# Last feed-forward network: two jobs on unnormalised input, the root's table loaded early, and products without use in two waits

## What was changed

In the last layer, ScalarE writes xg = x times the gain of the last norm, chunk by chunk, beside the squares. `gap` returns after its first sums; the sums of the new x are interleaved chunk by chunk with the first job of `up(0)`, and both jobs of its first slot read xg. The second slot's jobs read h as before. VectorE multiplies the bank of the first two jobs by the reciprocal root once they are done, and ScalarE waits for that. Twelve products of ones with the identity go to bank 1 ahead of `up(0)` in the last layer, and seven to bank 3 ahead of `turn_p(0)` in both layers; no one reads them. `y_squares` begins with a square root of one column, which loads the root's table, before it waits for the first bank.

```diff
@@ -326,6 +326,8 @@
         cat2, yb2 = A(8704, KC, T), A(6656, KC, T)
         ca = A(8704, 2, 4, T)
         fT = A(10752, 2, 2, T)
+        xg = A(12800, KC, T)
+        warm = S(1)
 
 
         ld_first, ld_par, ld_cst, ld_x, ld_mem, ld_dft, ld_sgu, out_done = [
@@ -1146,6 +1148,11 @@
                         pe.wait_ge(xp_ok, k // 2)
                     mm(bank(3, T), ones, sq[:, c, :], c == 0, c == KC - 1, xs_ps if c == KC - 1 else None)
 
+            def idle_products(b, n):
+
+                for _ in range(n):
+                    mm(bank(b, P), ones, ident)
+
             def out_proj(k, src, chunk_ready):
 
                 for n in range(4):
@@ -1164,8 +1171,9 @@
                 if l < LAYERS:
                     mem_kv(l, fill[0])
                 sums(k)
-                if l < LAYERS:
-                    mem_kv(l, fill[1])
+                if l == LAYERS:
+                    return
+                mem_kv(l, fill[1])
                 sums(k + 1)
                 if l < LAYERS:
                     mem_kv(l, fill[2])
@@ -1254,9 +1262,11 @@
                 def turn_p(u):
 
                     g, q = 16 * l + u, u % 2
-                    pe.wait_ge(p_ok, g + 1)
                     if g:
                         pe.wait_ge(pt_ev, g)
+                    if u == 0:
+                        idle_products(3, 7)
+                    pe.wait_ge(p_ok, g + 1)
                     for kt in range(TT):
                         for t in range(TT):
                             mm(bank(3, TT, T)[:, kt, t * P:t * P + P], Pb[q][:, t, kt * P:kt * P + P], ident,
@@ -1388,19 +1398,27 @@
 
                 def up(i):
                     f = FFN_PAIRS * l + i
+                    ahead = i == 0 and l + 1 == LAYERS
                     if i == 0:
                         pe.wait_ge(late_ev, ljobs[0])
                     if f >= 2:
                         pe.wait_ge(f_ok, f - 1)
+                    if ahead:
+                        idle_products(1, 12)
                     for w in range(2):
                         s = arrive()
+                        src = xg if ahead and w == 0 else h
                         for half in range(2):
                             for c in range(KC):
                                 last = c == KC - 1
-                                if i == 0 and w == 0 and half == 0:
+                                if ahead and w + half == 0:
+                                    pe.wait_ge(xq_ok, 8 * (n0 + 4) + c + 1)
+                                elif i == 0 and half == 0 and w == int(ahead):
                                     pe.wait_ge(hc_ok, h0 + 16 + c + 1)
-                                mm(bank(2 * (i % 2) + w, 2, T)[:, half, :], wA(s, c, half), h[:, c, :], c == 0, last,
-                                   up_ps if last and half and w else None)
+                                mm(bank(2 * (i % 2) + w, 2, T)[:, half, :], wA(s, c, half), src[:, c, :], c == 0, last,
+                                   up_ps if last and half and (w or ahead) else None)
+                                if ahead and w + half == 0:
+                                    mm(bank(3, T), ones, sq[:, c, :], c == 0, last, xs_ps if last else None)
                         release()
 
                 def down(i):
@@ -1754,10 +1772,12 @@
                     b = late_take()
                     late_out(km[:, j, :] if j < 8 else vm[:, j % 2, (j // 2 - 4) * T:(j // 2 - 3) * T], bank(b, T))
 
-            def x_squares(x_at):
+            def x_squares(x_at, g=None):
 
                 for c in range(KC):
                     act.wait_ge(xc_ok, x_at + c + 1)
+                    if g is not None:
+                        nc.scalar.mul(xg[:, c, :], xT[:, c, :], g[:, c:c + 1])
                     A_(sq[:, c, :], xT[:, c, :], ACT.Square).then_inc(xq_ok, 1)
 
             def x_root(k):
@@ -1767,6 +1787,7 @@
 
             def y_squares(m, y, g):
 
+                A_(warm, C("ones")[:, 0:1], ACT.Sqrt)
                 for n in range(4):
                     act.wait_ge(y_sum, 4 * m + n + 1)
                     A_(sq[:, 2 * n:2 * n + 2, :], bank(4 + n, 2, T), ACT.Square).then_inc(xq_ok, 2)
@@ -1781,7 +1802,7 @@
                 x_root(k)
                 if l < LAYERS:
                     evac_kv(l, 1)
-                x_squares(x_at)
+                x_squares(x_at, PR(f"ffn_pre{l - 1}") if l == LAYERS else None)
                 if l < LAYERS:
                     evac_kv(l, KV_GAP[1] - 1)
                 x_root(k + 1)
@@ -1939,7 +1960,9 @@
                 for i in range(FFN_PAIRS):
                     f = FFN_PAIRS * l + i
                     q = i % 2
-                    act.wait_ge(up_ps, f + 1)
+                    act.wait_ge(up_ps, f + 1 + l // (LAYERS - 1))
+                    if i == 0 and l + 1 == LAYERS:
+                        act.wait_ge(hc_ok, 24 * LAYERS + 1)
                     for k in range(4):
                         ch = 2 * i + k % 2 + 22 * (k // 2)
                         a = A_(ca[:, q, k, :], bank(2 * q + k // 2, 2, T)[:, k % 2, :], ACT.Identity,
@@ -2494,6 +2517,9 @@
                     normalize(u)
                 add_scaled(yb2, n0 + 3, 3 * l + 1)
                 scaled(h, n0 + 4, PR(f"ffn_pre{l}"), hc_ok)
+                if l + 1 == LAYERS:
+                    dve.wait_ge(up_ps, FFN_PAIRS * l + 1)
+                    tt(bank(0, 2, T), bank(0, 2, T), over(rs[:, 0:T], [P, 2, T])).then_inc(hc_ok, 1)
                 fw = PR(f"fconv{l}", 3, 44)
                 for i_ in range(FFN_PAIRS):
                     f = FFN_PAIRS * l + i_
```

## The program it belongs to

```python
def rms_norm(x, g):
    xf = x.astype(jnp.float32)
    y = xf * lax.rsqrt(jnp.mean(xf * xf, axis=-1, keepdims=True) + EPS)
    return (y * g.astype(jnp.float32)).astype(x.dtype)
...
def conv_ffn(h, w_up, conv_w, conv_b, w_down):
    a = h @ w_up
    a = lax.conv_general_dilated(
        a, conv_w[:, None, :], window_strides=(1,),
        padding=((CONV_WIDTH // 2, CONV_WIDTH // 2),),
        dimension_numbers=('NWC', 'WIO', 'NWC'),
        feature_group_count=2 * D_FF) + conv_b
    g, u = jnp.split(a, 2, axis=-1)
    return (jax.nn.gelu(g, approximate=True) * u) @ w_down
...
    for l in range(DEPTH_2):
        ...
        x = x + rms_norm(mix, mix_post_g[l])
        h = rms_norm(x, mem_pre_g[l])
        mem_n = rms_norm(mem, mem_kv_g[l])
        x = x + rms_norm(memory_cross_attention(h, mem_n, mem_w_q[l], mem_w_kv[l], mem_w_o[l]), mem_post_g[l])
        h = rms_norm(x, ffn_pre_g[l])
        x = x + rms_norm(conv_ffn(h, ffn_w_up[l], ffn_conv_w[l], ffn_conv_b[l], ffn_w_down[l]), ffn_post_g[l])
```

## Where the time went without the edit

| What | us |
|---|---|
| median of 3 runs (lowest, highest) | 1911.46 (1905.4, 1913.5) |
| the profiled execution: its time, its span | 1911.13, 1909.3 |
| TensorE busy, share of the span | 1805.6, 95% |
| VectorE busy, ScalarE busy | 522.8, 428.6 |
| mean granted TensorE clock | 0.974 |
| 8 products of 128x256 at full clock (chain, at 1515.87) | 3.46 |
| end of the very last sums' products | 1898.26 |
| the last table load; the last root starts | 1897.29 to 1898.57; 1898.58 |

### Profiler output for the unedited kernel

One profiled execution on the slowest core, in us unless ns is written; L12 is line 12 of the kernel. 1 busy time (PEld: TensorE's weight loads), 2 busy tenths in 40 slices (PEclk: granted clock), 3 DMA queues, 4 the chain that ended last, 5 costly groups with the idle time before them and its releaser, 6 DMA issues.

```text
span 1909.3 us, 25012 instructions
## 1 busy us (share of the span) xinstructions
PE 1805.6 (95%) x10346; PEld 1402.3 (73%) x10346; DVE 522.8 (27%) x1141; ACT 428.6 (22%) x925; POOL 89.7 (5%) x84
## 2 busy tenths in 40 slices
PE   6969898899999999999999999999999999899997
PEld 3665676666666666678678888888887688788886
DVE  3779441400000000022431212121134312212113
ACT  2532221111011010121452221111214522211112
POOL 0251000100000000010000100000000000000000
PEclk9889899899999999999999999999999999899999
DMA  9101178299999999973323333444433133234420
GB/s 397 44 22 67 65 273 344 91 398 423 421 422 422 421 422 422 422 315 138 114 85 117 125 111 134 153 154 154 154 138 132 45 132 111 88 135 153 153 89 22
DMA packets 53645, 383.32 MB, mean 201 GB/s; under 512 B 6208, under 2 KB 6336, under 8 KB 7360
## 3 DMA queue, kind: packets, MB, share of 16 engines
q1 hardware_dynamic: 52272, 376.97, 50.5%
q10 hardware_dynamic: 1296, 5.24, 0.7%
HBM read 381.14 MB, written 1.05 MB: 200 GB/s over the span
## 4 chain that ended last, share of the span: by engine, by line
PE 87%; DVE 9%; ACT 3%; issue 1%; DMA 1%; ACTq 0%; DVEq 0%
PE ps L589 84%; DVE arena L1975 3%; PE ps L587 2%; DVE ring L1969 1%; DVE arena L1969 1%; PE ps L646 1%; DVE arena L1972 1%; DMA ipos<-in_pos 1%; ACT arena L1733 1%; DVE small L2442 0%; DVE ring L2108 0%; DVE arena L1983 0%; DVE arena L2340 0%; ACT L1468 0%; ACT arena L1841 0%
## 5 line engine op out<-in xcount | busy, mean ns | idle before, releaser
L589 PE MATMUL ps<-arena,ring 128*128 128x256 f32 (+2 forms) x3680 | 828.8, 387 | 9.0 <-DVE arena L1975 3.8
L589 PEld LDWEIGHTS ps<-arena,ring 128*128 128x128 f32 x3680 | 693.9, 192 | 134.9 <-issue 42.0
L589 PE MATMUL ps<-ring,arena 128*64 128x256 f32 (+4 forms) x3168 | 486.9, 419 | 0.0
L589 PEld LDWEIGHTS ps<-ring,arena 128*64 128x64 f32 (+1 forms) x3168 | 294.8, 148 | 175.6 <-issue 87.9
L589 PE MATMUL ps<-arena 128*128 128x128 f32 (+5 forms) x1256 | 202.8, 322 | 6.6 <-DVE rounds_i L2296 1.8
L589 PEld LDWEIGHTS ps<-arena 128*128 128x128 f32 (+3 forms) x1256 | 166.9, 189 | 38.3 <-issue 23.6
L1975 DVE SCALAR_TENSOR_TENSOR arena<-ps,par,arena 128x255 f32<-128x255 f32 (+1 forms) x178 | 74.3, 479 | 337.0 <-ACT arena L1945 335.5
L589 PE MATMUL ps<-ring 128*128 128x256 f32 (+2 forms) x896 | 114.4, 299 | 8.6 <-DVE ring L2126 7.8
L589 PEld LDWEIGHTS ps<-ring 128*128 128x128 f32 (+2 forms) x896 | 97.4, 161 | 22.0 <-issue 9.9
L1945 ACT ACTIVATE arena<-ps,par 128x256 f32<-128x256 f32 x88 | 42.5, 564 | 313.4 <-PE ps L589 313.4
L587 PE MATMUL ps<-cst,arena 128*128 128x128 f32 (+1 forms) x400 | 63.7, 296 | 38.5 <-DVE arena L1969 18.7
(11 more groups left out here) (177 smaller groups left out, 861.3 us busy)
## 6 DMA issues: line engine op xcount, KB each, us to landing
ring<-in_stream SPq DMA_DIRECT2D x358, 1024.0 KB, 10.6
arena<-in_xc ACTq DMA_DIRECT2D x1, 1024.0 KB, 5.3
xT<-in_xc ACTq DMA_DIRECT2D x1, 1024.0 KB, 9.0
arena<-in_mem ACTq DMA_DIRECT2D x1, 1024.0 KB, 4.7
out_y<-xT ACTq DMA_DIRECT2D x2, 512.0 KB, 2.6
ring<-in_dft ACTq DMA_DIRECT2D x1, 512.0 KB, 7.8
arena<-in_sguw ACTq DMA_DIRECT2D x2, 256.0 KB, 2.6
par<-in_par SPq DMA_DIRECT2D x1, 511.5 KB, 24.2
```

The costliest lines, as they stand in the source:

```text
L589: i = nc.tensor.matmul(out, lhsT, rhs, start=start, stop=stop, skip_group_check=skip)
```

## Measured

New time over old: 0.998, so close to no change.

The kernel with the change takes 1905.96 us (median of 20 runs, 1898.4 to 1908.62) against 1908.74 us (20 runs, 1903.41 to 1913.7) for the kernel before. The ratio is 0.998, 95% interval 0.9971 to 0.9989: 3.8 us less by the ratio (2.1 to 5.5 by its interval) and 2.8 between the medians. Measured a second time the ratio was 0.996 (0.9947 to 0.9974): 7.6 us less by the ratio, 5.7 between the medians (1905.62 against 1911.31). The forecast was 11.9 us less. The profiled execution took 1906.2 us.

What follows compares the result with a forecast made beforehand. TensorE was taken to bound the kernel where the change acts. The gains 8.2 (network's start) + 3.4 (softmax waits) + 0.3 (last root) = 11.9 us gave 1899.5 us, range 1894.5 to 1906.0.

Steps and rivals of the forecast that it cites:

- The bound: Whole kernel: TensorE bounds it where the change acts, with idles of 4.66 and 2.87 us before the last feed-forward network.
- The network's start: Start of the last feed-forward network: 24 products end at 1673.3 against 1681.56, 8.2 us less; second idle gone.
- The seven products: Wait before each layer's first transposed softmax tile: seven products (1.5 us) should keep the clock, 2 x 1.7 = 3.4 us.
- The early table load: Root starts 0.84 us earlier at the last network's start; the very last root could start 0.3 us earlier.
- The other four places: The other table loads lie under filler products and give nothing.
- The twelve products: Idle before the last network: about 0.22 us each, 2.6 in all; if they hold the clock, eight chunks cost 6.9 us.
- The prediction's case of no gain: Idle products fail to hold the clock: 16 interleaved products cost 6.9 us more, 3.4 stay lost; 1.6 us remain, 1909.9 us.

## Review

### Why the prediction was right in its direction and wrong in its size

**The bound: right.** TensorE limits the kernel, and what was to be had lay in the waits in front of the last feed-forward network, which have no filler work.

**The network's start: right in mechanism, and too large as a difference.** The prediction had the first two jobs on unnormalised input, together with the early table load and the twelve products, take 8.2 us off. After the change this stretch, from the start of the last sums' products to ScalarE's first read, took 23.91 or 23.92 us in every one of the five profiles of kernels that have all three pieces. Before it took 31.85 us in the profile that the prediction used: 7.9 us less. But a second profile of the unchanged kernel has 28.85 us: with the same waits of 4.66 and 2.87 us the clock was low only once instead of twice. The gain is thus 4.9 to 7.9 us, and the prediction took one profile of before, its slow outcome, for the typical one. The change removes this difference as well: behind a remaining wait of 1.65 us the granted clock stayed at 1.00, the upper of its two levels (2.4 GHz).

**The seven products: wrong.** The prediction said that the wait of 2.26 us at the first softmax tile of each layer makes the clock fall, and that seven products in it would save 2 x 1.7 = 3.4 us. They did fill the wait (0.71 us left), and the clock behind it stayed up, but it fell at the fifth tile, 29 us later, behind a wait of 1.94 us (clock 0.64 and 0.79 over two stretches of 3 us, where the first profile before has 1.00). The attentions took 83.68 and 70.61 us, against 83.55 and 70.64. The step that failed is the reading of a low clock behind a wait as a fixed price of that wait. It is the outcome of one execution: a second profile of the unchanged kernel has the clock at 1.00 behind the same waits of 2.27 us in both layers, and low behind those of 1.85 us at the fifth tile (0.59 and 0.50 over 3 us), with attentions of 83.56 and 70.42 us. Each attention pays for a low stretch, 1.5 to 1.8 us, at one of the two waits (in one case of ten at both), so filling the first alone saves nothing. Over the five profiles in which the first wait is unfilled, two layers each, the clock fell behind it in four cases of ten; in the five in which it is filled and the fifth is not, it fell at the fifth tile in all ten. With everything but the seven products kept, the ratios were 0.9963 and 0.9973, not worse than the full change's 0.998 and 0.996. With seven products at the fifth tile too, both drops were gone (81.93 and 69.15 us, ratio 0.9952), but in that profile the clock fell instead ahead of each attention, among products of 128x32 with no wait in front, and the 3.2 us came back; whether the two fills pay on average is not shown. The Trainium skill, in TensorE: Matmul & The Clock Gate, Part 1, says of a kernel's first products that the number of slow ones changes from run to run with the moment at which the kernel starts. The traces here have such a change in the middle of a kernel: the same code at full clock in one profile and low in another.

**The early table load: priced too low at one place, by one profile.** The prediction gave it 0.84 us at the network's start and 0.3 us at the end. With the early load and the seven products left out the network's start took 26.31 us instead of 23.91 (without the seven alone it stayed 23.91): about 0.8 us directly, and 1.6 us with the clock low behind a wait of 2.47 instead of 1.65 us. That is one profile; the kernel's time does not show it (ratio 0.9975). At the end it gave 0.26 us between the profiles of before and after, but this stretch varies by 0.4 us among kernels that all have it. The other four places gave nothing, as forecast. The load itself takes 1.28 us in the profile before, from 1651.31 to 1652.59. The Trainium skill, in ScalarE: Activation LUTs, What ACT_TABLE_LOAD costs, gives about 1283 ns for it, which agrees, and a drain of about 1380 ns on top. That drain does not show here, and the measurement decides: the load begins 0.02 us behind the last eviction and the root 0.02 us behind the load.

```profile
1650.46 0.83 ACT L1774 ACTIVATE arena<-ps,par 128x256 f32<-128x256 f32 x2
...
1652.61 0.38 ACT L1468 ACTIVATE arena<-ps 128x256 f32<-128x256 f32 x1
```

**The twelve products: right, and smaller.** Without them the wait is 4.33 us, the clock falls to 0.57 over the next 4 us, and the start takes 25.34 us: they are worth 1.4 us in that profile, and nothing that the time shows (ratio 0.998 without them, 0.998 and 0.996 with them). The prediction's case of no gain had the clock at half for all 16 interleaved products, 6.9 us more; even without the twelve products it was back at 1.00 after 4 us.

**The whole.** The main cause of the measured 3.8 us (7.6 us the second time) is the rebuilt start of the last network: left alone, without the seven products and the early load, it takes 4.8 us off (ratio 0.9975, 0.9963 to 0.9986). Of the 11.9 us forecast, 3.4 never came, because each attention pays for a low stretch with or without the seven products, and up to 3.0 were a slow outcome of the profile before. What is left of the network's start and the end, 4.9 to 7.9 plus 0.3, overlaps the intervals of the two measurements (2.1 to 5.5 and 5.0 to 10.1 us). That 1905.96 us still lies in the stated range, at its edge, is partly luck: the forecast counted from 1911.46 us, the median of three runs, and twenty gave 1908.74.

What stays open: the seven products put alone into the kernel before made it slower, 1911.85 us (ratio 1.0012, 1.0 to 1.0024) and 1914.55 us (1.002, 1.0008 to 1.0031), while the unchanged kernel against itself gave 0.9994. The loss is of the clock: the mean granted clock of the twelve runs was 0.9718, against 0.9739 in the twelve of the unchanged kernel beside them, an estimated 4.1 us (1 less the clock, times the span) of the 5.2 us between the mean times. In the two profiles of it the attentions are as long as before; the network's start is at its slow 31.95 us both times, and the experts begin at 429.12 and 429.34 us against 424.58 and 426.92. Whether the products shift the execution so that the clock falls twice at the network's start more often was not tried; the full change has no second wait there, and its start took 23.91 us each time. The start of the experts, ahead of anything that the diff touches, ranged from 420.54 to 431.37 us over eleven profiles, with a mean clock from 0.92 down to 0.90 ahead of it, and was 6 us apart with the same code. It was 426.04 to 431.37 in the six profiles with seven products somewhere and 420.54 to 430.41 in the five without; these overlap, so they cannot tell whether the products lengthen the first block.

### What to carry to other kernels

A low clock behind a short wait, seen in one profile, is not a price that filling the wait gives back: here it came again at the next unfilled wait, and the same code had it in one execution and not in the next. Filling one wait of several gave nothing, and filling both was not shown to give more. Judge by the length of the stretch to a later anchor, not by the clock at the wait. What did pay was to take the waits away: work that needs only the unnormalised input in front, the normalising factor put on the result afterwards. Take two or three profiles of the kernel before when the forecast hangs on differences of a few microseconds in 1900.

### What the runs showed of the hardware that was not expected

- Where the granted clock fell differed between executions of one kernel: behind the waits of 4.66 and 2.87 us in one profile of the kernel before, behind the first alone in the other (31.85 and 28.85 us).
- A wait of 2.27 us did not cost the clock (1.00) in the second profile of the kernel before where, 29 us later, one of 1.85 us did (0.59), in both layers; in the first profile it was the other way round.
- The clock also fell where TensorE had not waited for 19 us: 0.57 and 0.58 over 4 us among products of 128x32, in one profile at both layers, and 1.00 at the same products in another.
- Seven products that no one reads, in a wait that they fit into, made a kernel slower, 3.8 us by the ratio in twelve runs (and 2.3 us, at the edge of the noise, in ten others), without a longer stretch where they stand and with a lower mean clock (0.9718 against 0.9739).
- 0.8 us more of waiting went with 2.4 us more in one profile, where the clock fell behind it (26.31 against 23.91 us).
